# The mixer's output projection in three fp32r steps instead of one full-precision product

## The diff under test

The weight units of the output projection join the units that are split. Their high parts get a pair of places of their own, heads and recurrent branch a high and a low buffer, and a place is now waited for by its own kind of unit. TensorE takes the recurrent branch first and the heads then. ScalarE and VectorE split unit 0 ahead of the projection, unit 1 at its start, unit d+1 ahead of the residual addition of block d for d = 1 to 6, and the first two query units ahead of block 7's addition and behind it (before: ahead of block 6's and behind block 7's).

```diff
--- before.py
+++ after.py
@@ -277,6 +277,11 @@
         mg_lo = over("mg_lo", [P, KD, MEM], at["ring"] + 4 * (UP + 13056))
         kvw_hi = [over("kvw_hi0", [P, SLOT], at["sq"]), over("kvw_hi1", [P, SLOT], at["hT"])]
         dw_lo = over("dw_lo", [P, DSLOTS * SLOT], at["ring"])
+        out_hi = [over("out_hi0", [P, 10 * P], at["ring"] + 4 * UP), over("out_hi1", [P, 10 * P], at["ring"] + 4 * (UP + 10 * P))]
+        la_hi = over("la_hi", [P, 2, T], at["ring"] + 4 * (UP + 20 * P))
+        la_lo = over("la_lo", [P, 2, T], at["low"] + 4 * 6912)
+        o_hi = over("o_hi", [P, HEADS, T], at["ring"] + 4 * (UP + 3456))
+        o_lo = over("o_lo", [P, HEADS, T], at["low"] + 4 * 2304)
 
         w_hi = over("w_hi", [P, SPLITS * SLOT], at["hT"])
         w_lo = over("w_lo", [P, SPLITS * SLOT], at["hT"] + 4 * SPLITS * SLOT)
@@ -391,6 +396,10 @@
         dw_hi_done = sem("dw_hi_done")
         dw_split = sem("dw_split")
         h_hi_done = sem("h_hi_done")
+        la_hi_done = sem("la_hi_done")
+        la_split = sem("la_split")
+        o_hi_done = sem("o_hi_done")
+        o_split = sem("o_split")
         mg_hi_done = sem("mg_hi_done")
         mg_split = sem("mg_split")
         h_split = sem("h_split")
@@ -454,7 +463,11 @@
         ATT_LAST = CHUNK_NO["ox", 8 * LAYERS - 1] + 1
 
 
-        SPLIT_UNITS = [n for n, unit in enumerate(units) if unit[0] != "in" and unit[0] != "out"]
+        SPLIT_UNITS = [n for n, unit in enumerate(units) if unit[0] != "in"]
+        KINDS = [{"wk": "kv", "wv": "kv", "out": "out"}.get(units[n][0], "dw") for n in SPLIT_UNITS]
+        NTH = [KINDS[:m].count(kind) for m, kind in enumerate(KINDS)]
+        PLACE_BEFORE = [next((p for p in range(m) if KINDS[p] == kind and NTH[p] == NTH[m] - 2), None)
+                        for m, kind in enumerate(KINDS)]
         H_BASE = {1: 0, 2: 2 * KD, 4: 3 * KD}
         SPLIT_NORM = {1: 0, 2: KD, 4: 2 * KD}
         POOLED = [1, 2, 3, 4, 5]
@@ -469,10 +482,10 @@
                 eng.wait_ge(chunk_ready, unit_last[n] + 1)
 
         def hi_place(n, m):
-            return (kvw_hi if units[n][0] in ("wk", "wv") else dw_hi)[m % 2]
+            return {"kv": kvw_hi, "out": out_hi, "dw": dw_hi}[KINDS[m]][NTH[m] % 2]
 
         def unit_words(n):
-            return STEPS * P if units[n][0] == "w2" else SLOT
+            return {"w2": STEPS * P, "out": 10 * P}.get(units[n][0], SLOT)
 
         def slot(n, *dims):
             return view(ring, (n % DSLOTS) * SLOT, *dims)
@@ -966,14 +979,18 @@
                 kv_unit(14, 2)
 
                 for d in range(KD):
-                    w = next_unit(10, P)
+                    wh, wl = next_split_unit(10, P)
                     b = open_bank("out")
+                    if d == 0:
+                        pe.wait_ge(la_split, l + 1)
+                    for j in range(2):
+                        split_mm(ps[:, b, 0:T], wh[:, 8 + j, :], wl[:, 8 + j, :], la_hi[:, j, :], la_lo[:, j, :],
+                                 j == 0, False)
                     for h in range(HEADS):
                         if d == 0:
-                            pe.wait_ge(mix_ready, HEADS * l + h + 1)
-                        mm(ps[:, b, 0:T], w[0:DV, h, :], o_t[0:DV, h, :], h == 0, False)
-                    for j in range(2):
-                        last = mm(ps[:, b, 0:T], w[:, 8 + j, :], la[:, j, :], False, j == 1)
+                            pe.wait_ge(o_split, HEADS * l + h + 1)
+                        last = split_mm(ps[:, b, 0:T], wh[0:DV, h, :], wl[0:DV, h, :], o_hi[0:DV, h, :], o_lo[0:DV, h, :],
+                                        False, h == HEADS - 1)
                     close_bank(last)
 
                 def turn_keys(g):
@@ -1261,9 +1278,13 @@
                     n = SPLIT_UNITS[m]
                     st["m"] += 1
                     act.wait_ge(unit_in[n % DSLOTS], landed[n])
-                    if m >= 2:
-                        unit_used(act, SPLIT_UNITS[m - 2])
-                    f(view(hi_place(n, m), 0, unit_words(n)), slot(n, unit_words(n)), ACT.Copy).then_inc(dw_hi_done, 1)
+                    if PLACE_BEFORE[m] is not None:
+                        unit_used(act, SPLIT_UNITS[PLACE_BEFORE[m]])
+                    if units[n][0] == "out":
+                        f(view(hi_place(n, m), 0, 8 * P)[0:DV, :], slot(n, 8 * P)[0:DV, :], ACT.Copy)
+                        f(hi_place(n, m)[:, 8 * P:10 * P], slot(n, 10 * P)[:, 8 * P:10 * P], ACT.Copy).then_inc(dw_hi_done, 1)
+                    else:
+                        f(view(hi_place(n, m), 0, unit_words(n)), slot(n, unit_words(n)), ACT.Copy).then_inc(dw_hi_done, 1)
 
             def norm(i, wait_tile, before={}, gains=None):
                 nc.scalar.preload_act_table_set("natural_log_exp_and_others")
@@ -1459,15 +1480,22 @@
                 kv_copy(10, 2)
                 nc.scalar.preload_act_table_set("natural_log_exp_and_others")
 
+                act.wait_ge(qdec_ready, l + 1)
+                f(la_hi[:, :, :], la[:, :, :], ACT.Copy).then_inc(la_hi_done, 1)
                 for h in range(HEADS):
                     if h == 4:
                         kv_copy(12, 1)
+                        unit_hi()
                     act.wait_ge(o_ready, 8 * l + h + 1)
                     if h == 0:
                         act.wait_ge(a_ready, l + 1)
                         act.wait_ge(qdec_ready, l + 1)
                     f(osq[0:DV, h, :], ps[0:DV, 4 + h % 4, 0:T], ACT.Square).then_inc(osq_ready, 1)
                     f(o_t[0:DV, h, :], ps[0:DV, 4 + h % 4, 0:T], ACT.Copy).then_inc(o_taken, 1)
+                def head_hi(h):
+                    act.wait_ge(mix_ready, HEADS * l + h + 1)
+                    f(o_hi[0:DV, h, :], o_t[0:DV, h, :], ACT.Copy).then_inc(o_hi_done, 1)
+
                 for h in range(HEADS):
                     if h == 4:
                         kv_copy(13, 1)
@@ -1475,9 +1503,15 @@
                     f(osq[0:DV, h, :], ps[0:DV, b, 0:T], ACT.Ln, scale=1.0 / DV, bias=epsc[0:DV, 0:1]).then_inc(act_emptied, 1)
                     act.wait_ge(act_emptied, emptied("oss", 8 * l + h))
                     f(osq[0:DV, h, :], osq[0:DV, h, :], ACT.Exp, scale=-0.5).then_inc(ors_ready, 1)
-                kv_copy(14, 2)
-
-                norm(3 * l + 1, added("out", 8 * l), {6: 1, 8: 1}, c_xa + 8 * l)
+                    if h > 1:
+                        head_hi(h - 2)
+                head_hi(HEADS - 2)
+                head_hi(HEADS - 1)
+                kv_copy(14, 1)
+                unit_hi()
+                kv_copy(15, 1)
+
+                norm(3 * l + 1, added("out", 8 * l), {d: 1 for d in range(1, KD + 1)}, c_xa + 8 * l)
                 unit_hi(4)
 
                 def exps(t, g):
@@ -1661,8 +1695,11 @@
                     n = SPLIT_UNITS[m]
                     st["m"] += 1
                     dve.wait_ge(dw_hi_done, m + 1)
-                    V.tensor_tensor(view(dw_lo, (n % DSLOTS) * SLOT, unit_words(n)), slot(n, unit_words(n)),
-                                    view(hi_place(n, m), 0, unit_words(n)).bitcast(F32), ALU.subtract).then_inc(dw_split, 1)
+                    parts = [(DV, 0, 8 * P), (P, 8 * P, 10 * P)] if units[n][0] == "out" else [(P, 0, unit_words(n))]
+                    for rows_, c0, c1 in parts:
+                        ins_ = V.tensor_tensor(view(dw_lo, (n % DSLOTS) * SLOT, c1)[0:rows_, c0:c1], slot(n, c1)[0:rows_, c0:c1],
+                                               hi_place(n, m)[0:rows_, c0:c1].bitcast(F32), ALU.subtract)
+                    ins_.then_inc(dw_split, 1)
 
             def add_residual(tag, before={}, split=None, scaled=False):
 
@@ -1928,6 +1965,8 @@
                         unit_lo()
                 unit_lo(2)
 
+                dve.wait_ge(la_hi_done, l + 1)
+                V.tensor_tensor(la_lo[:, :, :], la[:, :, :], la_hi[:, :, :].bitcast(F32), ALU.subtract).then_inc(la_split, 1)
                 dve.wait_ge(gate_silu, l + 1)
                 done = st["s"]
                 for h in range(HEADS):
@@ -1936,11 +1975,22 @@
                     V.scalar_tensor_tensor(out=o_t[0:DV, h, :], in0=o_t[0:DV, h, :], scalar=par2[0:DV, col:col + 1],
                                            in1=gate[0:DV, h, :], op0=ALU.mult, op1=ALU.mult).then_inc(dve_step, 1)
                     st["s"] += 1
+                def head_lo(h):
+                    dve.wait_ge(o_hi_done, HEADS * l + h + 1)
+                    V.tensor_tensor(o_lo[0:DV, h, :], o_t[0:DV, h, :], o_hi[0:DV, h, :].bitcast(F32), ALU.subtract
+                                    ).then_inc(o_split, 1)
+
+                unit_lo()
                 for h in range(HEADS):
                     dve.wait_ge(dve_step, done + h + 1)
                     dve.wait_ge(ors_ready, 8 * l + h + 1)
                     V.tensor_tensor(o_t[0:DV, h, :], o_t[0:DV, h, :], osq[0:DV, h, :], ALU.mult).then_inc(mix_ready, 1)
-                add_residual("out", {6: 1, 8: 1}, (3 * l + 1, c_xa + 8 * l, xa_lo))
```

(6 more changed lines are left out.)

## The program it belongs to

```python
def head_rms(o, g):
    B, T, H, V = o.shape
    of = o.astype(jnp.float32)
    of = of * lax.rsqrt(jnp.mean(of * of, axis=-1, keepdims=True) + EPS)
    return (of.reshape(B, T, H * V) * g.astype(jnp.float32)).astype(o.dtype)
...
    for l in range(DEPTH):
        h = rms_norm(x, W['norm_mix'][l])
...
        x = x + jnp.concatenate([o_gla, o_hg, o_rg], axis=-1) @ W['w_out'][l]
        h = rms_norm(x, W['norm_xattn'][l])
        x = x + mem_attend(h, mem_k[l], mem_v[l], W['xa_wq'][l], W['xa_wo'][l])
        h = rms_norm(x, W['norm_ffn'][l])
```

## Baseline

| what | value |
|---|---|
| time, median of 3 | 1712.17 us (1711.34 to 1716.26) |
| the profiled execution's own time | 1720.85 us |
| its span | 1719.1 us |
| TensorE matmul busy (PE) | 1689.3 us, 98% |
| VectorE busy (DVE) | 1101.5 us, 64% |
| ScalarE busy (ACT) | 926.2 us, 54% |
| share of TensorE in the chain that ended last | 95% |
| mean granted TensorE clock | 0.991 of full speed |

### Its profile

One profiled execution on the slowest core, in us unless ns is written; L12 is line 12 of the kernel. 1 busy time (PEld: TensorE's weight loads), 2 busy tenths in 40 slices (PEclk: granted clock), 3 DMA queues, 4 the chain that ended last, 5 costly groups with the idle time before them and its releaser, 6 DMA issues.

```text
span 1719.1 us, 28021 instructions
## 1 busy us (share of the span) xinstructions
PE 1689.3 (98%) x11465; PEld 1370.6 (80%) x11465; DVE 1101.5 (64%) x1156; ACT 926.2 (54%) x991; POOL 104.8 (6%) x152
## 2 busy tenths in 40 slices
PE   7999999999999999999999999999999999999997
PEld 6788989899999777988887777777777777777765
DVE  5155525555544225733638878798887879888797
ACT  2334533444443122462347767677776767677675
POOL 3000210020000000011011000000000000000000
PEclk9999899999999999999999999999999999999999
DMA  9125345155455623426277989899898989989891
GB/s 217 40 91 173 126 135 186 61 177 163 158 150 169 130 74 106 151 70 222 83 287 273 380 312 390 316 379 367 324 378 311 387 320 380 367 323 378 315 384 68
DMA packets 274750, 400.53 MB, mean 233 GB/s; under 512 B 24892, under 2 KB 165848, under 8 KB 274664
## 3 DMA queue, kind: packets, MB, share of 16 engines
q1 hardware_dynamic: 263568, 381.58, 64.1%
q0 software_dynamic: 6176, 15.27, 2.4%
q10 hardware_dynamic: 4920, 2.43, 0.5%
HBM read 387.66 MB, written 11.58 MB: 232 GB/s over the span
## 4 chain that ended last, share of the span: by engine, by line
PE 95%; ACT 2%; DVE 2%; DMA 1%; issue 1%; SPq 0%; DVEq 0%; ACTq 0%
PE ps L700 93%; ACT ring L1255 1%; PE ps L1167 1%; PE ps L987 0%; ACT low L1255 0%; DVE dw_lo L1664 0%; DMA ring<-in_ffd_w_dram 0%; DMA ring<-in_x_sample_dram 0%; PE ps L783 0%; ACT kvw_hi L1255 0%; PE ps L919 0%; DVE att L1966 0%; ACT L1255 0%; PE ps L1116 0%; PE ps L861 0%
## 5 line engine op out<-in xcount | busy, mean ns | idle before, releaser
L2094 DVE TENSOR_TENSOR w_lo<-ring,w_hi 128x2048 fp32r<-128x2048 f32 x264 | 602.6, 2289 | 83.7 <-ACT w_hi L1255 80.1
L1255 ACT ACTIVATE w_hi<-ring 128x2048 fp32r<-128x2048 f32 x264 | 505.5, 1917 | 129.8 <-PE ps L700 129.7
L700 PE MATMUL ps<-w_hi,hg_hi 128*96 128x512 f32 (+1 forms) x768 | 290.4, 378 | 1.5 <-DVE hg_lo L2083 1.5
L700 PE MATMUL ps<-w_hi,hg_lo 128*96 128x512 f32 (+1 forms) x768 | 288.7, 376 | 0.0
L700 PE MATMUL ps<-w_lo,hg_hi 128*96 128x512 f32 (+1 forms) x768 | 287.0, 374 | 0.0
L1664 DVE TENSOR_TENSOR dw_lo<-ring,dw_hi 128x2048 fp32r<-128x2048 f32 (+1 forms) x54 | 113.0, 2093 | 107.4 <-ACT dw_hi L1255 107.4
L700 PEld LDWEIGHTS ps<-w_hi,hg_hi 128*96 128x96 f32 x768 | 124.0, 161 | 45.8 <-DVE w_lo L2094 2.1
L700 PEld LDWEIGHTS ps<-w_hi,hg_lo 128*96 128x96 f32 x768 | 123.9, 161 | 45.0
L700 PEld LDWEIGHTS ps<-w_lo,hg_hi 128*96 128x96 f32 x768 | 124.3, 162 | 43.3
L1255 ACT ACTIVATE dw_hi<-ring 128x2048 fp32r<-128x2048 f32 (+1 forms) x54 | 94.6, 1753 | 110.6 <-PE ps L700 83.4
L700 PE MATMUL ps<-h_hi,dw_hi 128*128 128x288 f32 x480 | 143.4, 299 | 0.0
(11 more groups left out here) (310 smaller groups left out, 2647.5 us busy)
## 6 DMA issues: line engine op xcount, KB each, us to landing
ring<-in_moe_w_dram SPq DMA_DIRECT2D x264, 1024.0 KB, 5.8
ring<-in_ffd_w_dram SPq DMA_DIRECT2D x22, 1024.0 KB, 5.1
ring<-in_ffd_w_dram SPq DMA_DIRECT2D x16, 704.0 KB, 4.5
ring<-in_w_in_dram SPq DMA_DIRECT2D x14, 768.0 KB, 4.3
ring<-in_w_in_dram SPq DMA_DIRECT2D x8, 1024.0 KB, 5.4
ring<-in_xa_wk_dram SPq DMA_DIRECT2D x8, 1024.0 KB, 4.9
ring<-in_xa_wv_dram SPq DMA_DIRECT2D x8, 1024.0 KB, 5.9
ring<-in_xa_wq_dram SPq DMA_DIRECT2D x8, 1024.0 KB, 4.9
```

Of the source, the lines that this page charges most:

```text
L700: return nc.tensor.matmul(out, lhsT, rhs, start=first, stop=last)
L1255: return nc.scalar.activation(out, in_, func, **kw)
L2094: V.tensor_tensor(view(w_lo, off, SLOT), view(ring, moe_slot(u) * SLOT, SLOT), view(w_hi, off, SLOT).bitcast(F32), ALU.subtract).then_inc( ...
```

## On the chip

Change in run time: -0.32%.

The changed kernel took 1710.19 us (median of 15) beside 1717.04 us for the kernel before (median of 15, the three of the table above and twelve taken next to the changed kernel's). The ratio is 0.9968 with a 95% interval of 0.9954 to 0.9981: 0.32% less, about 5.5 us, between 3.3 and 7.9.

A forecast was written before the change was run, and what follows sets the result against it. The prediction took the kernel, and the stretch changed, to be bound by TensorE. It summed 2 x 3.2 us saved in the projections less 0.6 to 1.2 to 5.2 us, giving 1707.0 us, range 1700.0 to 1714.0 us.

The forecast's parts named there:

- A three-step product costs TensorE 0.40 us against 0.485: Output projection: ten products a block would take 4.0 us, 0.85 us less; sixteen blocks would give 13.6 us.
- Most of it is lost in splitting the weights: Output projection: most of the 13.6 us goes into weight splits on ScalarE and VectorE, leaving 3.2 us saved a layer.
- late output weights: Output projection, part of the strongest opposite case: weights land later than their split wants them; time about 1718 us.
- That loop takes 4.25 to 4.3 us a block: Output projection: the ScalarE and VectorE loop from block d's addition closes after 4.25 to 4.3 us, above TensorE's 4.0.
- The first query unit is ready 5.6 us after block 6's addition: End of output projection: first query unit, split at full size, ready about 5.6 us after block 6's addition; block 7 takes 4.0.
- The work ahead costs nothing in layer 0 and up to 0.6 us in layer 1: Ahead of the projection: nearly free in ScalarE's 6.00 us idle; head copies may delay layer 1's last memory blocks 0.6 us.
- bad case, a loop of 5.1 us: Output projection: late output weights, or longer ScalarE work ahead keeping TensorE idle, make a loop cost 5.1 us; about 1718 us.

## Looking back

### Why the prediction was right, and where it was off

The forecast was 1707.0 us from 1712.17, a ratio of 0.9970; measured were 0.9968 and 1710.19 us, inside the range of 1700 to 1714. That the two came so close is in part luck, since two terms of the sum were off in opposite ways; and the time alone matches less well, as the kernel before took 1717.04 us beside the changed one. The main cause of the gain is that TensorE's block got shorter, from 4.85 us to 4.0, and the main limit is that most of this goes into waiting for the weight splits (ScalarE writes a unit's rounded high part, VectorE the difference as its low part). The steps of the forecast came out so:

- **A three-step product costs TensorE 0.40 us against 0.485.** Right. With nearly all of the weight splits cut away the blocks of thirty steps ended 4.00 us apart; with the steps put back to full precision and the splits kept, the first pair stood 4.85 us apart again. That last run gives the main cause of the gain: it took 1.0025 of the time of the kernel before, where the changed kernel took 0.9968, and its two projections took 7.6 us more than the changed kernel's. The Trainium skill says in "FP8 and Floating Point Precision", under TensorE Precision Notes, that true FP32 takes four passes through the array. The trace agrees roughly: 0.485 us against 0.133 us for one fp32r step is 3.6.
- **Most of it is lost in splitting the weights.** Right. Thirty-two us of TensorE's steps took 36.44 and 36.48 us: of 6.6 us a layer that the steps offer (38.6 less 32.0), 2.15 came through and 4.45 went into waiting for splits, the first query unit's among them, and into starting again behind each wait. With those splits cut away a projection took 34.1 us. With all splits kept but the high part written ahead of the scaled high part and the square, and GpSimd's large transfers moved out of the way, it took 33.6 us in layer 0 (35.1 in layer 1, where a unit landed late) and the kernel 0.9952 of the time before. So it is the row of addition, scaled high part, square, high split and low split that costs, not the amount of work on ScalarE and VectorE. The forecast also named late output weights as a danger; in the changed kernel ScalarE waited for none.
- **That loop takes 4.25 to 4.3 us a block.** This is the term that was mis-sized. The six gaps between additions took 26.7 us, 4.46 each, where 25.6 had been counted (the block ahead of them took 4.18 us to its addition, for 4.0 counted). The loop without disturbance is as long as forecast: with GpSimd's sum of squares given to TensorE, two blocks took 8.55 us, 4.28 each. In the changed kernel GpSimd's addition (0.82 us) runs beside every second low split, where GpSimd first issues a transfer (0.74 us) and so begins later, and stretches it from 1.56 to 2.01 us; two blocks then take 9.02. GpSimd issued its transfers in the run without its sum too, and there all splits took 1.56 us, so it is the addition. The sum had counted ScalarE and VectorE only and left GpSimd's additions behind the squares out.
- **The first query unit is ready 5.6 us after block 6's addition.** Right: 5.53 us (256.41 to 261.94).
- **The work ahead costs nothing in layer 0 and up to 0.6 us in layer 1.** It cost nothing. At full clock the stretch from the second group of heads' intra-block products to the projection took 20.13 us in layer 1 of the kernel before (746.93 to 767.06) and 20.15 us in layer 0 of the run without GpSimd's sum, which has the changed kernel's code there (200.03 to 220.18). In layer 1 itself it took 20.14 us (738.10 to 758.24) in the run with the weight splits cut, whose code up to there is the changed kernel's too. Two of the rows that begin these stretches, of the kernel before and of the run without GpSimd's sum:

```profile
746.93 3.54 PE L700 MATMUL ps<-ring,low 128*96 128x128 f32 x24
```

```profile
200.03 3.54 PE L715 MATMUL ps<-ring,low 128*96 128x128 f32 x24
```

The two misses point opposite ways: 6.4 us forecast for the two projections, 4.3 found; 0.6 to 1.2 taken off for the work ahead, none found. So 5.2 us was forecast with 4.3 us in the traces, and 5.5 (3.3 to 7.9) in the times, which the traces' 4.3 lies within. With each time multiplied by its mean granted clock, which is an estimate of the time at full clock, the changed kernel stands 4.8 to 5.4 us below the kernel before, so about 1 us or less is left open. The forecast's own sum also held slips: 38.6 less 35.3 is 3.3 us a layer and not 3.2, and 6.4 less 0.6 to 1.2 is 5.2 to 5.8, of which it took the lower end. Its bad case, a loop of 5.1 us, comes to about 1716 by the same terms, not 1718.

### What to carry to other kernels

When an operand has to be prepared before a cheaper form of product can use it, price the new path through the other engines in its order, from the event that releases it to the event that needs it, and compare that with the new, shorter block, not with the old one. Work on an engine that is half idle still sets the pace if it stands in a row behind the result it follows. Before it is moved earlier, look at when its input lands: here three slots and another engine's 1 MB loads made a better order useless until the loads were moved too. And where kernels differ by a few tenths of a per cent, put the granted clock beside each time: two of the kernels here looked no faster than the one before, and their projections were.

### What the runs showed of the hardware

- A VectorE subtraction of two SBUF operands (96 x 1024 and 128 x 256 words) took 1.56 us alone. It took 2.01 to 2.03 us where a GpSimd addition of 128 x 288 (0.82 us) had begun just before it, and 2.16 or 2.17 us where the addition began while it ran; the addition then took 1.07 to 1.46 us itself. With no such additions in the stage all took 1.56 us. The Trainium skill says in "GPSIMD Engine Reference", under Specifications, that GpSimd's SBUF interfaces are shared with VectorE, with contention for instructions with two SBUF inputs. The trace agrees, and here VectorE lost 0.45 to 0.6 us to each such addition.
- TensorE's granted clock fell to half (1.2 GHz) for some 3 to 7 us at places that change between executions: two such stretches between 199 and 220 us before, one in the changed kernel, none with GpSimd's sum left out. TensorE had been busy from 190 us on before each of these three. Another, in the run with the high parts early, came just behind a wait of 2.60 us, and its steps stood 0.24 us apart instead of 0.133.
- The first projection began at 228.81, 225.50 and 220.18 us in these three executions, with the same code or more of it ahead. Not all of that is such stretches. The same group of products ahead of all such stretches began at 193.78, 193.51 and 190.45 us, and that difference arose in the first norm, whose sixteen products took 7.17, 7.02 and 4.15 us while the granted clock read 1.00 in all three. What made them slower isn't shown. The spread is more than the whole gain, so a single pair of spans would not have shown it.
